# First weights by tile of x on one queue, ten idle products, and the forget logits four units later

**Profiler page.** How to read it: one execution, slowest core, us unless ns; L and a number is a source line. 1 busy time by engine, 2 the same in 40 slices (tenths; PEclk the granted TensorE clock), 3 DMA queues, 4 the chain that set the end, 5 groups by cost and what they waited for, 6 DMA issues and landing times.

```text
span 919.7 us, 16714 instructions
## 1 busy us (share of the span) xinstructions
PE 900.4 (98%) x6384; PEld 875.7 (95%) x6384; DVE 598.3 (65%) x1279; ACT 498.8 (54%) x938; POOL 149.0 (16%) x247
## 2 busy tenths in 40 slices
PE   8999999999999999999999999999999999999996
PEld 7989999998999999999899999999989999999996
DVE  5886654887756666546568756648777666665554
ACT  6956554545755555433388565544476555554331
POOL 1335693000000000000010375900000000001000
PEclk9999999998999999999999999999999999999998
DMA  8655597542555454555435465864416544556521
GB/s 259 205 183 166 168 90 209 182 142 66 173 156 153 138 158 142 149 150 160 141 111 157 133 201 165 110 210 143 157 54 198 153 146 142 157 149 195 172 83 58
DMA packets 48558, 139.88 MB, mean 152 GB/s; under 512 B 7908, under 2 KB 14016, under 8 KB 48480
## 3 DMA queue, kind: packets, MB, share of 16 engines
q1 hardware_dynamic: 39088, 124.43, 45.3%
q0 software_dynamic: 8144, 13.41, 6.7%
q10 hardware_dynamic: 1248, 0.98, 0.4%
HBM read 132.67 MB, written 6.24 MB: 151 GB/s over the span
## 4 chain that ended last, share of the span: by engine, by line
PE 94%; DVE 2%; ACT 0%; issue 0%
PE bank L711 28%; PE bank L713 28%; PE bank L712 28%; PE bank L995 2%; PE bank L797 2%; PE bank L753 1%; PE bank L754 1%; PE bank L757 1%; PE bank L967 1%; PE bank L964 1%; PE bank L953 1%; DVE w_lo L1285 0%; PE bank L935 0%; DVE raw L1588 0%; DVE raw L1580 0%; DVE roped_b L1518 0%
## 5 line engine op out<-in xcount | busy, mean ns | idle before, releaser
L711 PE MATMUL bank<-act_hi,w_hi 128*128 128x320 f32 x1280 | 399.1, 312 | 0.6 <-DVE w_lo L1285 0.6
L713 PE MATMUL bank<-act_hi,w_lo 128*128 128x320 f32 x1280 | 395.5, 309 | 0.0
L712 PE MATMUL bank<-act_lo,w_hi 128*128 128x320 f32 x1280 | 395.4, 309 | 0.0
L1285 DVE TENSOR_TENSOR w_lo<-raw,w_hi 128x1024 fp32r<-128x1024 f32 (+1 forms) x233 | 281.9, 1212 | 102.6 <-ACT w_hi L1040 101.7
L1040 ACT CAST w_hi<-raw 128x1024 fp32r<-128x1024 f32 (+1 forms) x233 | 240.2, 1032 | 152.3 <-PE bank L713 147.1
L711 PEld LDWEIGHTS bank<-act_hi,w_hi 128*128 128x128 f32 x1280 | 240.2, 188 | 7.8 <-issue 4.3
L712 PEld LDWEIGHTS bank<-act_lo,w_hi 128*128 128x128 f32 x1280 | 240.3, 188 | 0.0
L713 PEld LDWEIGHTS bank<-act_hi,w_lo 128*128 128x128 f32 x1280 | 240.2, 188 | 0.0
L711 PE MATMUL bank<-h_hi,w_hi 128*128 128x320 f32 x352 | 108.9, 309 | 0.0
L712 PE MATMUL bank<-h_lo,w_hi 128*128 128x320 f32 x352 | 108.8, 309 | 0.0
L713 PE MATMUL bank<-h_hi,w_lo 128*128 128x320 f32 x352 | 108.8, 309 | 0.0
(11 more groups left out here) (214 smaller groups left out, 1102.9 us busy)
## 6 DMA issues: line engine op xcount, KB each, us to landing
raw<-in_units SPq DMA_DIRECT2D x201, 512.0 KB, 3.7
raw<-in_units SPq DMA_DIRECT2D x32, 448.0 KB, 3.3
bias<-f_rows POOLq DMA_DIRECT2D x16, 192.0 KB, 3.1
kv<-v_rows POOLq DMA_DIRECT2D x10, 128.0 KB, 2.6
raw<-in_units SPq DMA_DIRECT2D x6, 192.0 KB, 7.6
out<-kv POOLq DMA_DIRECT2D x2, 512.0 KB
out<-raw SPq DMA_DIRECT2D x4, 256.0 KB, 2.2
xT<-in_x_t SPq DMA_DIRECT2D x6, 160.0 KB, 7.1
```

What stands on the lines that cost most here:

```text
L711: pe.matmul(out, wh, hi[:, k0 + c, :], start=begin and c == 0, stop=False)
L712: pe.matmul(out, wh, lo[:, k0 + c, :], start=False, stop=False)
L713: mm = pe.matmul(out, wl, hi[:, k0 + c, :], start=False, stop=end and c == n_chunks - 1)
L1285: ve.tensor_tensor(w_lo[:, slot, :, :].rearrange("p c e -> p (c e)")[:, 0:w], raw[:, slot, 0:w], hi.bitcast(F32), ALU.subtract).then_inc(l ...
```

**Old kernel.**

| | before |
|---|---|
| median of 3 runs | 922.44 us (920.44 to 923.2) |
| profiled execution | 921.67 us, span 919.7 us |
| TensorE busy | 900.4 us (98%), granted clock 0.99 |
| VectorE busy | 598.3 us (65%) |
| ScalarE busy | 498.8 us (54%) |
| GpSimd busy | 149.0 us (16%) |
| DMA | 139.88 MB, mean 152 GB/s |

**Computes.**

```python
for l in range(DEPTH):                    # DEPTH = 2
    z = x @ w_in                          # SWA q,k,v | FoX q,k,v | forget logits (8 columns) | gate_a | gate_b
    qa, ka = rope(qa), rope(ka)
    oa = sliding_window_attention(qa, ka, va, sink)           # 8 query heads, 2 key heads
    logf = log_sigmoid(fz + b_f)                              # forget logits
    F = cumsum(logf)
    ob = attention(qb, kb, vb, logits += F[t] - F[s])         # 8 heads
    y = (sigmoid(ga) * (oa @ w_pa) + sigmoid(gb) * (ob @ w_pb)) @ w_o
    x = layer_norm(ALPHA * x + y)
    x = layer_norm(ALPHA * x + (gelu(causal_conv3(x @ w_gate)) * (x @ w_up)) @ w_down)
```

**Modification.** The weights of the first three units of layer 0 are stored a second time in memory, by tile of x, so that one tile's part is a row of 384 floats for each partition instead of three pieces of 128 floats. They land in the same space of `raw` under another arrangement. All tiles of x and the weights of tiles 2 to 7 are issued from SyncE's queue; ScalarE's queue issues the weights of tiles 0 and 1. GpSimd's small inputs wait until tile 4 of x is there. ScalarE's first instruction waits for one constant instead of seven. There are ten idle products instead of twelve. In both layers the forget products move from behind unit 3 to behind unit 7, and the log sigmoid from behind unit 6 to behind unit 9.

```diff
-at_unit(3, "forget", 0)
-at_unit(6, "logf", 0)
+at_unit(7, "forget", 0)
+at_unit(9, "logf", 0)
...
         def first_weights(queue, c):
-            queue.dma_start(raw[:, 0:GROUP, c * P:(c + 1) * P],
-                            A["units"][0, 0:GROUP, :, c * P:(c + 1) * P].rearrange("u p e -> p u e"))\
-                .then_inc(first_in[c], 16)
-
+            queue.dma_start(first_raw[:, c, :], A["first"][c]).then_inc(first_in[c], 16)
+
+        first_raw = raw[:].rearrange("p s e -> p (s e)")[:, 0:GROUP * KC * P].rearrange("p (c e) -> p c e", c=KC)
...
             for c in range(KC):
-                if c >= KC // 2 or c % 2 == 0:
-                    first_x(sp, c)
-                if c >= KC // 2 or c % 2 == 1:
+                first_x(sp, c)
+                if c >= 2:
                     first_weights(sp, c)
...
+            pool.wait_ge(x_in[4], 16)
             small_inputs(pool, 0)
...
-            idle_products(12)
+            idle_products(10)
...
                 act.wait_ge(first_in[c], 16)
-                ins = sc.copy(w_hi[:, 0:GROUP, c, :], raw[:, 0:GROUP, c * P:(c + 1) * P])
+                ins = sc.copy(w_hi[:, 0:GROUP, c, :], first_raw[:, c, :].rearrange("p (u e) -> p u e", u=GROUP))
...
-            for c in range(KC // 2):
-                if c % 2 == 0:
-                    first_weights(act, c)
-                else:
-                    first_x(act, c)
-            act.wait_ge(set_once, 7)
+            for c in range(2):
+                first_weights(act, c)
+            act.wait_ge(set_once, 1)
...
-                ins = ve.tensor_tensor(w_lo[:, 0:GROUP, c, :], raw[:, 0:GROUP, c * P:(c + 1) * P],
+                ins = ve.tensor_tensor(w_lo[:, 0:GROUP, c, :], first_raw[:, c, :].rearrange("p (u e) -> p u e", u=GROUP),
                                        w_hi[:, 0:GROUP, c, :].bitcast(F32), ALU.subtract)
...
+    first = units[0, 0:GROUP].reshape(GROUP, P, KC, P).transpose(2, 1, 0, 3).reshape(KC, P, GROUP * P)
```

More of the change, by code:

```diff
@@ L1702, in laid_out @@
     forget = w["w_in"][:, :, C_F:C_F + NH].reshape(DEPTH, KC, P, NH)
-    return {"units": units, "x_t": x.T.reshape(KC, P, TOK),
+    return {"units": units, "first": first, "x_t": x.T.reshape(KC, P, TOK),
             "past_keys": keys.reshape(DEPTH, PAST, 5, P).transpose(0, 3, 2, 1).reshape(DEPTH, P, 5 * PAST),
```

**Estimate beforehand.** TensorE, busy for 98% of the span, was taken to set the time, so only its gaps could be won back. The terms 1.8 - 0.5 - 0.4 + 0.3 - 0.6 = 0.6 us saved gave 921.8 us, between 919.3 and 923.8.

**Effect.** The edit hardly moved the run time (+0.45%).

Over 20 runs of each kernel the change takes 924.36 us (median, 919.84 to 927.38) against 919.91 us before (917.83 to 923.2): a ratio of 1.0045, 95% interval 1.0032 to 1.0058. It is slower by 4.4 us. The profiled execution of after took 924.16 us with a span of 922.2 us, 2.5 us more than the span before. TensorE is busy 899.9 us, practically as before, so the loss does not come from added work.

A forecast was written before the change was run, and what follows sets the result against it.

The forecast's parts named there:

- I charge 0.3 us a layer, 0.6 us together: Logarithm moved behind the first scores: its 1.28 us table load shortly before the probability copies costs 0.6 us in all.
- the way to the other side: Logarithm delays copies by load and reload, about 2 us a layer; start gains only 1 us: 925.4 us; chance slower 0.09.
- 1.8 us at most: Kernel start: 1.2 us from x's fourth tile coming in turn, up to 0.6 us from real work beginning sooner.
- I charge 0.5 us: Fourth unit at the start: its weights come only a little earlier than TensorE now wants them, a 0.5 us loss.
- TensorE waits some 0.4 us: Fifth unit: without the 1.26 us forget products hiding its low part's arrival, TensorE waits some 0.4 us.
- 0.3 us back: Near 33 us: the 0.6 us wait for a low part may shrink, VectorE being freed of forget sums; 0.3 us gained.

The follow-up runs named there:

- the moved logits alone: Kernel before with only the forget products moved behind unit 7 and the log sigmoid behind unit 9, first transfers and idle products as before: 927.23 us, ratio 1.0061.

**Why the prediction was wrong.**

The prediction was 0.6 us faster, from 922.44 us (the median of the three runs at hand) to 921.8 us, with over 0.3% slower given 0.09. Over 20 runs of each, the kernel became 0.45% slower (1.0045, interval 1.0032 to 1.0058, 919.91 to 924.36 us).

**The main cause of the slowdown is the log sigmoid's new place behind unit 9.** Its logarithm needs another table on ScalarE, and the tanh of the next gate needs the old one back: two loads of 1.28 us, right ahead of the copies of the turned probabilities that TensorE waits for. The kernel before made two loads in each layer as well, but at places where TensorE did not come to wait for them. The wait grew from 0.74 to 2.37 us in layer 0 and from 0.74 to 2.46 us in layer 1, 3.35 us together. With another exponential in the logarithm's place, so that no table changes, the waits were 0.77 and 0.83 us and the kernel took 916.37 us, where the kernel before took 922.01 us beside it. With the forget products and the log sigmoid put back where they were and the new start kept, it took 918.08 us beside the same 922.01 us; with the log sigmoid alone moved late again, 923.41 us.

**The step that failed is "I charge 0.3 us a layer, 0.6 us together" for that move.** The mechanism was named, with the 1.28 us load, but the charge has no place for the reload, which stands only in the way to the other side; the size was off by more than five times, 1.63 and 1.72 us against 0.3. The trace before held what was needed: ScalarE's slack there, 2.15 us of waiting for TensorE ahead of the tanh in layer 1, must carry three operations of 0.47 us and two loads of 1.28 us, 3.97 us in all. The shortfall is about 1.8 us, an estimate that fits layer 1; in layer 0, where the slack was 1.66 us, the same reckoning gives 2.3 us and is too high. The prediction's own way to the other side, a whole load and a reload in both layers, about 2 us each, was the half of it that came; its other half, a start that gains only 1 us, was not.

**The start gained more than the prediction put in its sum.** "1.8 us at most" for the earlier start and the missing wait was sized well: the fourth unit's products began at 15.86 instead of 17.83 us, 1.97 us earlier. But "I charge 0.5 us" for the fourth unit's weights, to be taken off it, was a loss that did not come: they were rounded 3.1 us earlier (12.28 against 15.38 us) and TensorE did not wait. With the moved logits in both, the new start was worth 2.9 us (924.31 against 927.23 us). So this part erred to the careful side and hid some of the other error.

**The forget products had hidden a low part in both layers, not one.** "TensorE waits some 0.4 us": it was 0.67 us at the fifth unit of layer 0, and the same in layer 1, which the prediction left out. In layer 0 this cost nothing in the end: with only the forget products put back, TensorE reached the products with values at 51.24 instead of 51.27 us, because ScalarE's chain set that moment anyway. In layer 1 it cost some 1.0 us (35.49 against 34.47 us from the fourth unit to the products with values).

**"0.3 us back" at the low part near 33 us:** the whole 0.6 us went. The reason given, a VectorE freed of the forget sums, is not needed for it: with the forget products back in their old place and the new start kept, this wait was gone too. It was also gone with the moved logits alone.

The sum by the two profiles goes in four pieces. At the fourth unit of layer 0, after is 1.97 us ahead; at the first products with values 0.34 us (51.27 against 51.61 us), since the waits of 0.67 and 1.63 us nearly eat the start and the 0.60 us. From there to the fourth unit of layer 1 after takes 1.50 us less (419.03 against 420.53 us), though this change touches nothing there: the profile before has a longer time at half clock in it. In layer 1 after loses 2.64 us up to the products with values (35.49 against 32.85 us), 0.67 and 1.72 us of them in the two waits, and behind them 1.70 us more, nearly all in a stretch at half clock at 506 to 512 us. So the pieces that the change acts on make 2.30 of the 2.5 us between the spans, and the clock, up here and down there, the other 0.2 us.

What stays open is the distance between these 2.5 us and the 4.4 us of the medians. The likeliest reading is that the new gap is at times followed by a stretch at half clock. In four of the eight profiled executions (the change in both series, the new start with the log sigmoid alone late, the logits moved without the new start) a wait of 2.36 to 3.07 us stands in each layer, eight in all, and right behind five of the eight such a stretch follows. In the four others (the kernel before, the new start alone, no change of tables, the filled gap) the same wait is 0.26 to 0.83 us, and none of eight is followed by one. One stretch made the time from these products with values to the next pair's 15.40 us instead of 13.85 us, 1.55 us more. Five in eight, two waits a run, 1.55 us each is an estimate of 1.9 us, which with the 2.30 us of the waits makes 4.2 of the 4.4 us; with the gap filled by 14 idle products, the median clock of the runs was 0.993 instead of 0.990. But eight waits are few, and in a second series, where the median clock was 0.990 after and 0.992 before, the change was only 1.7 us slower (1.002, interval 0.9996 to 1.0044). So the waits and their cause are shown; the part of the clock, and with it the size of the loss, is not.

**What to carry to other kernels.**

Before an operation that needs another activation table is moved, list ScalarE's order at the new place and set both loads, there and back, against the slack that ScalarE has there: here a load cost nothing where ScalarE would have waited anyway, and two loads of 2.56 us lengthened TensorE's wait by 1.60 us where the slack was 0.78 us. An operation that seems idle filler may be hiding another engine's work; look at what TensorE would wait for if it were gone, in every layer. And when a change has several parts, time them apart: here the start alone was a gain of 3.9 us that the other part turned into a loss of 4.4 us in the first series, and of 1.7 us, not clear of noise, in the second.

**What the runs showed of the hardware that was not expected.**

The granted clock falls to half behind gaps in TensorE's work, but not behind the same gaps in each execution. Two windows of 2 us behind the first norm, TensorE alone, before and after (stretch, busy, clock, DMA share, GB/s):

```profile
220.00:222.00 2.00, 2.00 (x9) 0.50 0.03 8
222.00:224.00 2.00, 2.00 (x10) 0.50 0.00 0
```

```profile
220.00:222.00 2.00, 2.00 (x16) 1.00 0.00 0
222.00:224.00 2.00, 2.00 (x16) 1.00 0.00 0
```

The waits ahead of it are the same in both kernels (1.4 and 0.8 us). The same holds for the new wait of 2.4 us. After it in layer 1 the clock fell, from 508 to 510 us to half (the first row, after); after the equal wait in layer 0 it did not (the second row, after):

```profile
508.00:510.00 2.00, 2.00 (x9) 0.50 0.54 137
50.00:60.00 10.00, 8.73 (x72) 1.00 0.32 107
```

Over the 20 runs of after, the mean clock goes from 0.995 in the fastest run, 919.84 us, to 0.987 in the slowest, 927.38 us: 0.008 of 922 us is 7.4 us, and the spread is 7.5 us.

Several transfers in a row can come late in one execution and not in another. In the profiled execution of the second series of the change, three transfers of weight units issued at 577.7, 586.0 and 591.6 us took 22.3, 15.45 and 15.4 us, where the median of their kind is 4.0 us, and TensorE waited 1.8 us behind them at a place that the change does not touch. In the first profile of the change the longest of that stretch took 15.5 us and TensorE did not wait for it. What makes them late is not shown.
